# Small parameter vectors loaded as rows and turned to columns by one TensorE transpose

### What is the reference?

```
mod = silu(c) @ w_ada + b_ada                  # w_ada 1024 x 6144: six vectors of 1024
shift1, scale1, gate1, shift2, scale2, gate2 = split(mod, 6)
h = rms_norm(x, norm_mix) * (1 + scale1) + shift1
q, k, v = split(h @ w_qkv, 3)                  # 8 heads, two maps of 64 each
q, k = rms_norm(q, q_gain) / 8, rms_norm(k, k_gain)
p = softmax(q k^T + rel_bias[bucket(distance)]), causal, one for each map
lam = exp(sum(lam_q1 * lam_k1)) - exp(sum(lam_q2 * lam_k2)) + lambda_init
o = rms_norm((p[0] - lam * p[1]) @ v, sub_gain) * (1 - lambda_init)
x = x + gate1 * (o @ w_o)
h = rms_norm(x, norm_mlp) * (1 + scale2) + shift2
x = x + gate2 * (relu(h @ w1) ** 2 @ w2)
```

### What was edited?

b_ada, norm_mix, norm_mlp, the q and k gains and sub_gain are loaded as 67 rows of 128 elements in eight DMAs, all issued ahead of `round_hot`. TensorE transposes them in one operation to a free PSUM bank after piece 3, and VectorE copies the 67 columns to SBUF. The four lambda vectors, which were the last four of the twelve loads, are loaded after the bias row has been stored. The second load of b_ada (its last 4096 elements) is gone.

```
--- before.py
+++ after.py
@@ -46,6 +46,7 @@
 GH = BANK // OWN
 FC = 256
 FB = FC // P
+VECTORS = 8 * DB + 3
 
 
 def f32(ap):
@@ -95,12 +96,11 @@
         self.mod = sb("mod", [P, 6 * DB])
         self.affine = sb("affine", [P, 2, DB])
         self.c_silu = sb("c_silu", [P, DB])
-        self.b_ada = sb("b_ada", [P, 6 * DB])
-        self.norm_gain = sb("norm_gain", [P, 2, DB])
         self.neg_lambda = sb("neg_lambda", [P, 1])
-        self.q_gain = sb("q_gain", [P, 1])
-        self.k_gain = sb("k_gain", [P, 1])
-        self.sub_gain = sb("sub_gain", [P, 1])
+        self.columns = sb("columns", [P, VECTORS])
+        self.b_ada = self.columns[:, 0:6 * DB]
+        self.norm_gain = self.columns[:, 6 * DB:8 * DB].rearrange("p (n b) -> p n b", b=DB)
+        self.q_gain, self.k_gain, self.sub_gain = (self.columns[:, n:n + 1] for n in range(8 * DB, VECTORS))
 
 
 class Shared:
@@ -257,6 +257,7 @@
             rel_hi = sb("rel_hi", [BUCKETS + 1, 2 * HEADS], F32R, of=first_use)
             rel_lo = sb("rel_lo", [BUCKETS + 1, 2 * HEADS], F32R, of=first_use)
             hot_r = sb("hot_r", [BUCKETS + 1, 2, BANK], F32R, of=first_use)
+            vectors = sb("vectors", [VECTORS, P], of=first_use)
         h_lo = sb("h_lo", [P, DB, S], F32R)
         w_raw = sb("w_raw", [P, RAW, BANK])
         w_hi = sb("w_hi", [P, DB, BANK], F32R)
@@ -277,9 +278,10 @@
         ps_x = pb("ps_x", [P, GT])
         ps_mod = pb("ps_mod", [P, 6 * DB])
         ps_scale = ps[3]
+        ps_vec = ps[2]
 
         c_in = sem("c_in")
-        b_in = sem("b_late_in")
+        vec_mm = sem("vec_mm")
         rel_in = sem("rel_in")
         small_in = sem("small_in")
         hot_in = sem("hot_in")
@@ -329,7 +331,8 @@
         t_mm = sem("t_mm")
         qk_ok = sem("qk_ok")
         v_ok = sem("v_ok")
-        SMALL = 4 + 4 + 4
+        SMALL = 3 + 5
+        LAMBDAS = 4
 
         ada_v = ins["w_ada"][0].rearrange("(b p) n -> p b n", p=P)
         x_v = ins["x_t"].rearrange("(b p) s -> p b s", p=P)
@@ -467,21 +470,21 @@
             @block.scalar
             def _(act):
                 def load_small():
-                    col = lambda a: a.rearrange("(b p) -> p b", p=P)
-                    with nc.allow_non_contiguous_dma(reason="columns of small vectors"):
-                        loads = [(keep.b_ada[:, 0:2 * DB], col(ins["b_ada"][0])[:, 0:2 * DB]),
-                                 (keep.norm_gain[:, 0, :], col(ins["norm_mix"][0])),
-                                 (keep.norm_gain[:, 1, :], col(ins["norm_mlp"][0])),
-                                 (keep.sub_gain[:], col(ins["da_sub_gain"][0]))]
+                    row = lambda a: a.rearrange("(b p) -> b p", p=P)
+                    loads = [(vectors[0:6 * DB], row(ins["b_ada"][0])),
+                             (vectors[6 * DB:7 * DB], row(ins["norm_mix"][0])),
+                             (vectors[7 * DB:8 * DB], row(ins["norm_mlp"][0])),
+                             (vectors[8 * DB + 2:8 * DB + 3], ins["da_sub_gain"])]
+                    for n, name in enumerate(("da_q_gain", "da_k_gain")):
                         for half in range(2):
-                            at = slice(half * HD, half * HD + HD)
-                            for to, name in ((keep.q_gain, "da_q_gain"), (keep.k_gain, "da_k_gain")):
-                                loads.append((to[at], ins[name][0].rearrange("(p b) -> p b", b=1)))
-                        for n, name in enumerate(("da_lam_q1", "da_lam_k1", "da_lam_q2", "da_lam_k2")):
-                            loads.append((lam[:, n, :], ins[name].to_broadcast([P, HD])))
-                        assert len(loads) == SMALL
-                        for to, src in loads:
-                            act.dma_start(to, src).then_inc(small_in, 16)
+                            loads.append((vectors[8 * DB + n:8 * DB + n + 1, half * HD:half * HD + HD], ins[name]))
+                    assert len(loads) == SMALL
+                    for to, src in loads:
+                        act.dma_start(to, src).then_inc(small_in, 16)
+
+                def load_lambdas():
+                    for n, name in enumerate(("da_lam_q1", "da_lam_k1", "da_lam_q2", "da_lam_k2")):
+                        act.dma_start(lam[:, n, :], ins[name].to_broadcast([P, HD])).then_inc(c_in, 16)
 
                 def round_hot(n):
 
@@ -551,10 +554,10 @@
                 act.wait_ge(const_ok, 1)
                 act.wait_ge(c_in, 16)
                 nc.scalar.activation(ccol[:, 1, :], ccol[:, 0, :], ACT.Exp, scale=-1.0).then_inc(silu_a, 1)
+                load_small()
                 act.wait_ge(hot_in, 16)
                 for n in range(2):
                     round_hot(n)
-                load_small()
                 for n in range(ROWS):
                     bias_row(n)
                     if n + 2 < ROWS:
@@ -563,9 +566,7 @@
                         roots(0)
                 act.wait_ge(row_ok, ROWS)
                 act.dma_start(scr.bias_row, row[:]).then_inc(row_out, 16)
-                with nc.allow_non_contiguous_dma(reason="columns of a small vector"):
-                    act.dma_start(keep.b_ada[:, 2 * DB:], ins["b_ada"][0].rearrange("(b p) -> p b", p=P)[:, 2 * DB:]
-                                  ).then_inc(b_in, 16)
+                load_lambdas()
                 split(0, range(RAW))
                 act.wait_ge(mod_ok, 1)
                 for half in range(HALVES):
@@ -703,16 +704,18 @@
                 dve.wait_ge(ident_ok, 1)
                 for m in range(EARLY):
                     if m == SCALES + 1:
-                        dve.wait_ge(small_in, 16 * SMALL)
+                        dve.wait_ge(vec_mm, 1)
+                        nc.vector.tensor_copy(keep.columns[:], ps_vec[:, 0:VECTORS]).then_inc(mod_d, 1)
+                        dve.wait_ge(mod_d, 1)
                         dve.wait_ge(direct_mm, sum(m < SCALES for m in DIRECT))
                         dve.wait_ge(mod_mm, sum(m < SCALES for m in SUMMED))
                         nc.vector.tensor_tensor(keep.mod[:, DB:2 * DB], ps_scale[:, 0:DB], keep.b_ada[:, DB:2 * DB], ALU.add
                                                 ).then_inc(mod_d, 1)
-                        dve.wait_ge(mod_d, 1)
+                        dve.wait_ge(mod_d, 2)
                         nc.vector.scalar_tensor_tensor(out=keep.affine[:, 0, :], in0=keep.mod[:, DB:2 * DB], scalar=1.0,
                                                        in1=keep.norm_gain[:, 0, :], op0=ALU.add, op1=ALU.mult
                                                        ).then_inc(mod_d, 1)
-                        dve.wait_ge(mod_d, 2)
+                        dve.wait_ge(mod_d, 3)
                         normed_x(0)
                     if m in SUMMED:
                         sum_rows(m, ada[:, m % ADA_BUFS], ada_in[m % ADA_BUFS], 16 * (m // ADA_BUFS + 1))
@@ -723,6 +726,7 @@
                 nc.vector.tensor_tensor(keep.mod[:, 0:DB], ps_mod[:, 0:DB], keep.b_ada[:, 0:DB], ALU.add
                                         ).then_inc(mod_ok, 1)
                 dve.wait_ge(row_out, 16)
+                dve.wait_ge(c_in, 16 * (1 + LAMBDAS))
                 modulated_lo(0, range(HALVES))
                 root_diagonals(1)
                 for u in units[:2]:
@@ -750,7 +754,6 @@
                         m = LATE_AT[u.n]
                         sum_rows(m, late[:, m % 2], late_in[m % 2], 16 * ((m - EARLY) // 2 + 1))
                 dve.wait_ge(mod_mm, len(SUMMED))
-                dve.wait_ge(b_in, 16)
                 nc.vector.tensor_tensor(keep.mod[:, early:], ps_mod[:, early:], keep.b_ada[:, early:], ALU.add
                                         ).then_inc(mod_all, 1)
                 dve.wait_ge(mod_all, 1)
@@ -855,8 +858,11 @@
                     for n in itertools.islice(rows, 2):
                         bias_row(n)
                     if m == SCALES - 1:
+                        pe.wait_ge(ident_ok, 2)
+                        pe.wait_ge(small_in, 16 * SMALL)
+                        nc.tensor.transpose(ps_vec[:, 0:VECTORS], vectors[:], keep.ident[0:VECTORS, 0:VECTORS]
+                                            ).then_inc(vec_mm, 1)
                         spread_roots(0)
-                pe.wait_ge(ident_ok, 2)
                 pe.wait_ge(row_ok, ROWS)
                 keep_busy(nc, keep, ps_t[0][:, 0:P], 8)
                 for u in units:
```

More of the change, by code:

```diff
@@ L469, in load_small, with load_lambdas @@
                 def load_small():
[L470 to L475, removed]
-                        for half in range(2):
[L477 to L484, removed]
+                    row = lambda a: a.rearrange("(b p) -> b p", p=P)
+                    loads = [(vectors[0:6 * DB], row(ins["b_ada"][0])),
+                             (vectors[6 * DB:7 * DB], row(ins["norm_mix"][0])),
+                             (vectors[7 * DB:8 * DB], row(ins["norm_mlp"][0])),
+                             (vectors[8 * DB + 2:8 * DB + 3], ins["da_sub_gain"])]
```

(9 more changed lines are left out.)

### What did one profiled run look like?

How to read it: one execution, slowest core, us unless ns; L and a number is a source line. 1 busy time by engine, 2 the same in 40 slices (tenths; PEclk the granted TensorE clock), 3 DMA queues, 4 the chain that set the end, 5 groups by cost and what they waited for, 6 DMA issues and landing times. The chain is left out here.

```text
span 898.1 us, 11079 instructions; the slowest of 8 cores (882.1 to 898.1 us)
## 1 busy us (share of the span) xinstructions
PE 797.7 (89%) x4144; PEld 659.9 (73%) x4144; DVE 502.3 (56%) x948; ACT 377.6 (42%) x658; POOL 139.5 (16%) x110
## 2 busy tenths in 40 slices
PE   4298899999999899998999567888879699999998
PEld 3286688888889788886888345566567599999997
DVE  2165887432226566652000499999978665555554
ACT  1316776332235301121111577767764454444441
POOL 0013100000000000000000267765536100000000
PEclk9999999999999999998999979988899899999999
DMA  8677674231116778771193797765447086666631
GB/s 226 173 212 220 222 235 141 85 92 47 47 45 190 246 206 235 218 221 49 55 156 86 203 292 240 226 204 187 143 153 233 17 254 190 192 189 191 188 94 47
DMA packets 122081, 149.35 MB, mean 166 GB/s; under 512 B 17019, under 2 KB 95867, under 8 KB 119931
## 3 DMA queue, kind: packets, MB, share of 16 engines
q1 hardware_dynamic: 109344, 135.30, 51.7%
q0 software_dynamic: 3264, 12.58, 4.2%
q10 hardware_dynamic: 9420, 0.77, 0.9%
HBM read 129.55 MB, written 19.08 MB: 165 GB/s over the span
## 5 line engine op out<-in xcount | busy, mean ns | idle before, releaser
L826 PE MATMUL ps_p<-w_hi,h_hi 128*128 128x512 f32 x544 | 221.7, 408 | 6.1 <-DVE w_lo L663 4.1
L826 PE MATMUL ps_p<-w_hi,h_lo 128*128 128x512 f32 x544 | 214.8, 395 | 0.0
L826 PE MATMUL ps_p<-w_lo,h_hi 128*128 128x512 f32 x544 | 214.2, 394 | 0.0
L826 PEld LDWEIGHTS ps_p<-w_hi,h_hi 128*128 128x128 f32 x544 | 107.7, 198 | 27.6 <-DVE w_lo L663 4.9
L826 PEld LDWEIGHTS ps_p<-w_hi,h_lo 128*128 128x128 f32 x544 | 107.5, 198 | 21.5
L826 PEld LDWEIGHTS ps_p<-w_lo,h_hi 128*128 128x128 f32 x544 | 107.8, 198 | 18.8
L547 ACT COPY done<-ps_p 128x512 f32<-128x512 f32 x32 | 18.7, 587 | 156.2 <-DMA v<-done 84.6
L1791 DVE TENSOR_TENSOR w_lo<-w_raw,w_hi 128x2048 fp32r<-128x2048 f32 x15 | 34.4, 2294 | 71.3 <-ACT w_hi L1759 71.3
L1829 PE MATMUL ps_h<-h_hi,w_hi 128*128 128x256 f32 x256 | 71.7, 280 | 1.2 <-PEq L1481 1.2
L1829 PE MATMUL ps_h<-h_lo,w_hi 128*128 128x256 f32 x256 | 71.6, 280 | 0.0
L1829 PE MATMUL ps_h<-h_hi,w_lo 128*128 128x256 f32 x256 | 71.6, 280 | 0.0
(11 more groups left out here) (178 smaller groups left out, 1508.9 us busy)
## 6 DMA issues: line engine op xcount, KB each, us to landing
w_raw<-in_mlp_w SPq DMA_DIRECT2D x32, 1024.0 KB, 7.2
ada_late<-in_w_ada SPq DMA_DIRECT2D x16, 1024.0 KB, 8.2
bias<-bias_row SPq DMA_DIRECT2D x8, 2048.0 KB, 10.1
w_raw<-in_da_w_qkv SPq DMA_DIRECT2D x48, 256.0 KB, 4.1
ada_early<-in_w_ada SPq DMA_DIRECT2D x8, 1024.0 KB, 13.8
k_t<-done SPq DMA_DIRECT2D x32, 256.0 KB, 2.3
v<-done SPq DMA_DIRECT2D x32, 256.0 KB, 4.6
k_raw<-k_t SPq DMA_DIRECT2D x32, 256.0 KB, 5.3
```

What stands on the lines that cost most here:

```text
L826: mm = nc.tensor.matmul(ps[u.n % 4][:], h[:, d, tokens], w[:, d], start=(d == 0 and k == 0), stop=(d == DB - 1 and k == 2))
```

### How fast was the old version?

| | |
|---|---|
| time, median of 3 runs | 918.24 us (900.18 to 956.55) |
| the profiled execution's own time | 899.88 us |
| its span on the slowest core | 898.1 us (the others 882.1 to 894.2) |
| TensorE (PE) busy | 797.7 us, 89% |
| VectorE (DVE) busy | 502.3 us, 56% |
| ScalarE (ACT) busy | 377.6 us, 42% |
| GpSimd (POOL) busy | 139.5 us, 16% |
| moved by DMA | 149.35 MB in 122081 packets, of which 17019 are under 512 B |
| wait of TensorE in the bias row, L774 | 16.4 us, once |
| first product of the projection, L826 | 72.82 us after the start |

### What was predicted before the run?

The prediction took the start to be bound by the w_ada stream running dry while buffers wait on ScalarE's late copy. 11 us from the hole plus 2 for packets, less near 1 added, gave 899.9 - 12 = 888 us, range 878 to 905.

### Faster or slower?

The kernel now needs 0.73% less time.

The kernel with the change takes 0.9927 of the time before, 95% interval 0.9902 to 0.9952: a gain of 0.7%, or 6.6 us of 900, and the prediction had said 12. (The medians, 900.6 us over 10 executions and 900.73 us over 11 of the kernel before, also hold executions in which one half of the chip had a lower granted clock; the ratio leaves those out.) The profiled execution took 891.77 us, against 899.88 before.

The account below looks back on a forecast made before the run.

Parts of the forecast that it names:

- ScalarE's issues shrink to about 5 us: Before the rounding of the bucket table: with rows of 256 or 512 bytes, ScalarE's small-load issues take some 5 us in all.
- TensorE's 16 us wait goes: Ahead of the first product: TensorE no longer sits 16.36 us for ScalarE's copy of the first bias row, at 36.99 us.
- The added transpose, copy and later lambda loads: Ahead of the first product: the work the change adds costs near 1 us on the path.
- The hole in the transfers: w_ada stream, 37 to 50 us: 13 us at 40 GB/s hold 2 us at 251 GB/s, so about 11 us come out.
- The small packets ahead of the last piece: Small-load queue, 8 us of DMA time: the part ahead of the last w_ada piece gives an estimated 2 us more.
- The first product moves to 61 us: Projection's start: first product moves from 72.82 to about 61 us.
- the gain reaches the end: After the first product: TensorE is nearly always busy, so the 12 us should reach the end, at 888 us.
- The other side: Rival: w_ada traffic slows ScalarE's issues, not 4-byte elements; first product stays at 73 us or slips 5, time 900 to 905 us.

### Why the prediction had the mechanism right and the gain nearly twice too large

The main cause of the measured gain (ratio 0.9927) is that ScalarE is no longer held up by issuing loads of 4-byte elements. Twelve such issues occupied its queue for 29.9 us (26.1 to 31.8 us over the cores); as rows, and at the very same place in the program, they took 6.3 us (6.1 to 10.6), and that kernel ran at 0.9916 of the time before, as fast as the whole change within the intervals. With the rows kept and ScalarE made to wait before its first copy of the bias row instead, TensorE's wait was back at 17.9 us on the slowest core, and the kernel took 1.0074 of the time before. What part the smaller DMA time of the packets has in the gain beside this is not separated cleanly; on the even cores of that last kernel, with the packets gone, the first product came at 73.4 us against 70.4 before, so no gain from them is to be seen. The path is this: ScalarE copies the first bias row at 20.6 us instead of 35.7; TensorE loses its wait of 13 to 18 us for it; it frees the buffers sooner, so that the last w_ada pieces are asked for by 34.6 us instead of 48.2 on core 0; VectorE begins on the last of them at a mean of 51.5 us instead of 58.1; and the first product comes at 63.9 us instead of 70.3. From there on little changes: 417.9 and 418.3 us from the first to the last product.

Point by point:

- *ScalarE's issues shrink to about 5 us, and TensorE's 16 us wait goes.* Right. The eight issues run from 4.25 to 8.08 us on core 0, and the wait no longer appears.
- *The added transpose, copy and later lambda loads cost near 1 us.* Right in size: 0.35 us for the transpose and 0.23 us for the copy. The lambda loads, issued from 34.05 to 37.21 us on core 0, end long before ScalarE's next work, at 50.43 us.
- *The hole in the transfers gives 11 us.* In the kernel before, core 0 moved only 40 GB/s from 37 to 50 us, and the prediction took this stretch as filled at the 251 GB/s that followed it. This is the step that failed, in its size: "13 us at 40 GB/s hold 2 us of transfer at 251 GB/s, so about 11 us come out". It measured 6.7 us, the mean move of the last piece. The requests did come that much sooner, 11.9 us on average (35.1 instead of 47.0 us), but the last piece did not follow them. First, the stream did not keep the 251 GB/s: in that stretch it moved 209 GB/s on average over the cores, and 168 and 175 GB/s on cores 1 and 5. From the last request to VectorE's use of the piece it took 16.3 us, where it had taken 11.1 us. Second, the depth was read from one core. Over the eight it was 34 to 154 GB/s, 88 on average. By these two averages alone the same sum gives an estimated 7.5 us. But the depth does not sort the cores: with 34 GB/s on core 7 the first product moved by 3.8 us, with 50 on core 5 by 4.1, and with 40 on core 0 by 10.4 (the range over the eight is 3.1 to 11.5). Third, on cores 1, 3, 4 and 6 VectorE had not waited for the last piece before the change, since its own sums reached it late. After the change it waited for it on all eight, 5.4 to 11.4 us: the engines were ready and the stream was not.
- *The small packets ahead of the last piece cost 2 us more.* No run shows such a cost in the queue they were in. VectorE began on its first w_ada piece at a mean of 16.3 us with them and 15.9 us without, and on its second at 29.15 and 28.59 us, so up to there they cost at most 0.6 us; what came behind is hidden by the wait for TensorE. Issued from GpSimd's queue at the start, 4-byte elements made VectorE's first piece 5.2 us later than rows from the same queue did (26.25 against 21.01 us), so they can cost DMA time. But there they had moved with the queue.
- *The first product moves to 61 us, and the gain reaches the end.* The second half is right in the main: the first product moved by 6.4 us on average and the spans by some 5. The first half gave too much by 2.9 us on the mean, and it started from the 72.8 us of core 0 where the mean was 70.3.
- *The other side, that the w_ada traffic slows the issues whatever their shape, so that 900 to 905 us are possible.* It did not come true; the 6.3 us for twelve issues of rows at the old place, ahead of the first copy of the bias row, rule it out.

What limits the start now is in part the stream: with 2 MB of w_ada left out, the first product came another 4.0 us earlier. The odd cores get the last piece later than the even ones (53.9, 51.0, 55.2 and 53.9 us on cores 1, 3, 5 and 7, against 48.0 to 51.3). With the 3 MB that follow it held back until it had landed, it was used only 1.3 us earlier on average, but the odd cores had it at 49.4 us instead of 53.5 and the even ones at 51.0 instead of 49.4. In these profiled executions, then, the loads behind the last piece delay it on the odd cores. Why they do so there and not on the even cores stays open.

### What carries over to other kernels?

Here loads of scattered 4-byte elements cost most in the queue that issued them: look at the duration of the issues in the queue of an engine that also has to release others, and follow who waits for that engine's next real instruction. When such a wait is removed, the gain is not the wait but what the next limit leaves of it, here a stream of weights; read that limit on every core and not on the slowest alone. Here one of the two cores that gained most was the slowest one of the profile, and which core is slowest changes between executions of the same kernel: it was core 0, 1, 3 or 7 in nine executions of the kernel before.

### What did the hardware show that was not expected?

- The first of twelve issues with 4-byte elements took 0.40 us for 2,048 elements, and the next, for 1,024, took 7.12 us. The third, again for 1,024, took 5.98 us, and the fourth, for 128, 5.72 us. So an issue's length does not follow its own number of elements. A later load of 4,096 such elements, which followed only the store of the bias row, took 0.44 us to issue on four of the cores and at most 2.06 us on the others. This fits issues that wait for the loads before them, but no run was made for it. The second load as rows took 0.66 to 1.44 us. The Trainium skill (DMA: Bandwidth & Descriptors, section Issuing engines are not separate DMA queues) calls the sequencer's time for starting a DMA "usually small relative to the DMA itself"; in this trace it was 29.9 us of ScalarE's for twelve small loads, and the measurement decides.
- Issued from GpSimd's queue at its start instead, the twelve loads of 4-byte columns took that engine only 7.8 us, but the large loads of SyncE's queue slowed down beside them: 121 GB/s from 12 to 20 us on core 0, against 280 GB/s on the same core of the kernel before. As rows from the same queue it was 223 GB/s. The averages over the eight cores are 112, 278 and 181 GB/s. Moving the small loads to an idle engine freed ScalarE's queue, but slowed the large loads.
- VectorE's seven multiply-adds of a w_ada piece took 3.61 us alone and 7.43 us while GpSimd subtracted weight halves, and 3.61 us again in the same execution on core 2, where those subtractions began only at 55.83 us, after the sum. With the weight loads held back, so that the subtractions came later, it was 3.61 us on four of the cores and 4.5 to 4.6 us on the others. The Trainium skill (SBUF — State Buffer, section Who interferes with whom) says that a VectorE instruction with two inputs in SBUF contends with a GpSimd instruction that reads SBUF; the trace agrees.
